# Expert stages: the first expert's 64 places gathered alone in plain float32, the other places in pieces between the first experts' products

**Profiler page.** One profiled execution on the slowest core, in us unless ns is written; L12 is line 12 of the kernel. 1 busy time (PEld: TensorE's weight loads), 2 busy tenths in 40 slices (PEclk: granted clock), 3 DMA queues, 4 the chain that ended last, 5 costly groups with the idle time before them and its releaser, 6 DMA issues.

```text
span 3205.7 us, 43344 instructions
## 1 busy us (share of the span) xinstructions
PE 2869.8 (90%) x17606; PEld 2067.1 (64%) x17606; DVE 1459.7 (46%) x3256; ACT 779.5 (24%) x1481; POOL 0.2 (0%) x4
## 2 busy tenths in 40 slices
PE   5999876899899987689999989999999978999998
PEld 4998765799899876679966664333336666333333
DVE  3886445378687443545423332333332532333333
ACT  3331232333333223133223211111101241111010
POOL 0000000000000000000000000000000000000000
PEclk9999787999999977899998878999999988999999
DMA  8776210176577411025421116999995021999997
GB/s 331 280 272 238 79 53 1 53 261 265 193 270 272 174 66 40 1 79 197 179 98 40 53 53 255 427 428 427 427 427 202 31 106 67 384 428 427 427 428 318
DMA packets 71727, 701.80 MB, mean 219 GB/s; under 512 B 8672, under 2 KB 11104, under 8 KB 11232
## 3 DMA queue, kind: packets, MB, share of 16 engines
q1 hardware_dynamic: 71520, 698.91, 54.3%
HBM read 697.84 MB, written 1.05 MB: 218 GB/s over the span
## 4 chain that ended last, share of the span: by engine, by line
PE 49%; DMA 4%; DVE 2%; ACT 2%; issue 1%; DVEq 0%; ACTq 0%; SPq 0%
PE ps L1158 12%; PE ps L761 8%; PE ps L1179 6%; PE ps L1196 4%; DMA ring<-slabs 4%; PE ps L755 3%; PE ps L1374 2%; PE ps L1375 2%; PE ps L1376 2%; PE ps L1128 2%; PE ps L947 1%; DVE x L2649 1%; PE ps L1326 1%; PE ps L915 1%; PE ps L919 1%; PE ps L1167 1%
## 5 line engine op out<-in xcount | busy, mean ns | idle before, releaser
L1374 PE MATMUL ps<-arena_parts 128*128 128x256 f32 x2112 | 604.2, 286 | 24.1 <-DVE arena_parts L2896 24.1
L1375 PE MATMUL ps<-arena_parts 128*128 128x256 f32 x2112 | 600.2, 284 | 0.0
L1376 PE MATMUL ps<-arena_parts,ring_parts 128*128 128x256 f32 x2112 | 599.1, 284 | 0.0
L1158 PE MATMUL ps<-ring,arena 128*64 128x512 f32 x2048 | 472.9, 604 | 4.9 <-ACT arena L1841 4.9
L761 PE MATMUL ps<-h,ring 128*128 128x256 f32 (+1 forms) x1792 | 440.5, 406 | 27.0 <-DVE h L2279 10.0
L1374 PEld LDWEIGHTS ps<-arena_parts 128*128 128x128 f32 x2112 | 404.6, 192 | 25.5 <-issue 25.3
L761 PEld LDWEIGHTS ps<-h,ring 128*128 128x128 f32 x1792 | 357.1, 202 | 93.2 <-issue 11.3
L1376 PEld LDWEIGHTS ps<-arena_parts,ring_parts 128*128 128x128 f32 x2112 | 404.0, 191 | 0.0
L1375 PEld LDWEIGHTS ps<-arena_parts 128*128 128x128 f32 x2112 | 403.1, 191 | 0.3
L2812 DVE TENSOR_TENSOR ring_parts<-ring,arena_parts 128x2048 fp32r<-128x2048 f32 x132 | 299.1, 2289 | 70.0 <-ACT arena_parts L1545 69.9
L1545 ACT CAST arena_parts<-ring 128x2048 fp32r<-128x2048 f32 x132 | 249.1, 1904 | 298.2 <-DMA ring<-slabs 286.2
(11 more groups left out here) (356 smaller groups left out, 2658.0 us busy)
## 6 DMA issues: line engine op xcount, KB each, us to landing
ring<-slabs SPq DMA_DIRECT2D x192, 2048.0 KB, 14.9
ring<-slabs SPq DMA_DIRECT2D x278, 1024.0 KB, 5.3
constants<-const SPq DMA_DIRECT2D x1, 1372.5 KB, 7.3
x<-xT SPq DMA_DIRECT2D x1, 1024.0 KB, 9.7
outT<-x SPq DMA_DIRECT2D x1, 1024.0 KB, 4.7
vectors<-vec SPq DMA_DIRECT2D x1, 747.5 KB, 4.4
ring<-slabs SPq DMA_DIRECT2D x2, 128.0 KB, 3.6
arena<-pos SPq DMA_DIRECT2D x1, 128.0 KB, 7.5
```

Of the source, the lines that this page charges most:

```text
L1158: mm = nc.tensor.matmul(ps[W * hh:W * hh + W, e % 2, :], xe[:, e % 2, 4 * k + c], wt[:, c], start=(k == 0 and c == 0), stop=(k == 1 and c ...
L1374: nc.tensor.matmul(out, w_hi, v_hi, start=start, stop=False, skip_group_check=True)
L1375: nc.tensor.matmul(out, w_hi, v_lo, start=False, stop=False, skip_group_check=True)
L1376: return nc.tensor.matmul(out, w_lo, v_hi, start=False, stop=stop, skip_group_check=True)
```

**Starting point.**

| what | value |
|---|---|
| time, median of 3 runs | 3207.45 us (3206.36 to 3208.13) |
| the profiled execution's own time | 3207.47 us |
| its span in the trace | 3205.7 us |
| TensorE busy | 2869.8 us (90% of the span) |
| VectorE busy | 1459.7 us (46%) |
| ScalarE busy | 779.5 us (24%) |
| granted TensorE clock, mean over the span | 0.927 |
| weights read from HBM | 697.84 MB, mean 218 GB/s |

**Task.**

```python
def hier_moe(h, w_grp, b_grp, w_rt, b_rt, w_up, w_down):      # N_EXPERTS = 32, TOP_K = 2, D_EXPERT = 512
    xt = h.reshape(n_tok, dm)                                  # 272 tokens of 1024
    g_prob = jax.nn.softmax((xt @ w_grp) + b_grp, axis=-1)
    g_gate, g_idx = lax.top_k(g_prob, 1)
    e_logit = ((xt @ w_rt) + b_rt).reshape(n_tok, N_GROUPS, EXPERTS_PER_GROUP)
    e_logit = jnp.take_along_axis(e_logit, g_idx[:, :, None], axis=1)[:, 0]
    e_val, e_idx = lax.top_k(e_logit, TOP_K)
    gate = jax.nn.softmax(e_val, axis=-1) * g_gate
    expert = (g_idx * EXPERTS_PER_GROUP + e_idx).reshape(-1)
    order = jnp.argsort(expert)
    ...
    def expert_block(args):
        xb, e = args
        gate_up = xb @ w_up[e]
        a, u = jnp.split(gate_up, 2, axis=-1)
        return (jax.nn.silu(a) * u) @ w_down[e]
    ...
    y = y_pad.reshape(rows, dm)[dest] * w_sorted[:, None].astype(h.dtype)
    return jnp.zeros_like(xt).at[tok].add(y).reshape(bsz, length, dm)
```

**Change tried.** A product in plain float32 (`gather_first`) gathers places 0 to 63 alone, from a plain copy of the token rows that ScalarE makes in addition (`plain`); ScalarE copies its result straight into the first expert's XE. PM is filled for these 64 places first, then for 64 to 271, then for 272 to 543; all six low parts (`low_rows`) follow the first two fillings. The gather of all places 0 to 271 (the first 64 among them) is moved behind the branch and cut in two halves around the second half of the first expert's up products; the gather of places 272 to 543 is cut into three pieces, around the second half of the second expert's up products and the first expert's down products. On ScalarE the copies of these pieces take turns with the first two experts' activations.

```diff
@@ -1114,13 +1114,25 @@
                 for g in range(6):
                     await_("act", q, "htok", g)
 
-            def gather(q, half, mark_at, wait_at, banks):
+            def gather_first(q):
+
+                pm = part(PM, 3, SLOTS)
+                for t in range(3):
+                    await_("dve", q, "pm0", t)
+                await_("act", q, "plain", 5)
+                for k in range(KC):
+                    for t, (at, size) in enumerate(KT2):
+                        mm = nc.tensor.matmul(ps[:, 6, k * W:k * W + W], view(XS, 3, D)[0:size, t, k * P:(k + 1) * P],
+                                              pm[0:size, t, 0:W].bitcast(F32), start=(t == 0), stop=(t == 2))
+                mark(mm, q, "xs0")
+
+            def gather(q, half, ks, mark_at, wait_at, banks):
 
                 hi, lo, pm = part(HTOK, 3, D), part(HTLO, 3, D), part(PM, 3, SLOTS)
                 for t in range(3):
                     wait_at("dve", q, "pm", half, t)
-                for k in range(KC):
-                    wait_at("dve", q, "lo", 2 + 3 * (k // 4))
+                for k in ks:
+                    wait_at("dve", q, "lo", 5)
                     if k >= 4:
                         wait_at("act", q, "xs", half, k - 4)
                     for t, (at, size) in enumerate(KT2):
@@ -1197,8 +1209,15 @@
                                                   ge[rows64, e % 2], start=True, stop=True)
                         mark2(mm, "add", e, i)
 
+                ready = lambda engine, *key: (await2 if engine == "act" else await_)(engine, *key)
+                sort = lambda half, ks: gather(q, half, ks, mark2, ready, (4, 5, 6, 7))
+                await_("dve", q, "lo", 5)
                 up_part(0, 0)
+                sort(0, range(4))
                 up_part(0, 1)
+                sort(0, range(4, KC))
+                for k in range(4, KC):
+                    await2("act", q, "xs", 0, k)
                 mark2(slot_rows(q), "rows")
                 for e in range(NE):
                     if e + 1 < NE:
@@ -1206,11 +1225,14 @@
                     turn(e)
                     if e == 0:
                         await2("dve", "rows")
-                        gather(q, 1, mark2, lambda engine, *key: (await2 if engine == "act" else await_)(engine, *key),
-                               (4, 5, 6, 7))
+                        sort(1, range(2))
                     if e + 1 < NE:
                         up_part(e + 1, 1)
+                    if e == 0:
+                        sort(1, range(2, 5))
                     down_part(e)
+                    if e == 0:
+                        sort(1, range(5, KC))
                     if e:
                         combine(e - 1)
                 combine(NE - 1)
@@ -1286,8 +1308,7 @@
                         up(k + 1)
                     down(k)
 
-                for k in range(4, KC):
-                    await_("act", q, "xs", 0, k)
+                await_("dve", q, "lo", 5)
                 await2("dve", "gt")
                 for t, (at, size) in enumerate(KT2):
                     mm = nc.tensor.transpose(ps[0:NE, 7, at:at + size], view(GT, 3, NE)[0:size, t], ident[0:size, 0:size])
@@ -1307,7 +1328,7 @@
             def moe_pe(q, l, slab, h_at):
                 route(q, l, h_at)
                 sort_tokens(q, l)
-                gather(q, 0, mark, await_, (6, 7, 0, 1))
+                gather_first(q)
                 await_("dve", q, "ints")
                 most = pe.value_load(most_at, min_val=0, max_val=T2)
                 with pe.If(most > W):
@@ -1820,10 +1841,10 @@
                 await_("act", q, "hon0", KC - 1)
                 mark(nc.scalar.activation(sq[:], sq[:], ACT.Exp, scale=-0.5), q, "hon")
 
-            def take_sorted(q, half, mark_at, wait_at, banks):
+            def take_sorted(q, half, ks, mark_at, wait_at, banks):
 
                 xs = view(XS, KC, SLOTS + W)
-                for k in range(KC):
+                for k in ks:
                     wait_at("pe", q, "xs", half, k)
                     if half == 1 and k == 0:
                         await_("dve", q, "xpad")
@@ -1853,13 +1874,21 @@
                         await2("pe", "add", e - 2, 3)
                     mark2(nc.scalar.copy(ysb[:, e % 2], ps[:, 3, :]), "ysb", e)
 
-                await_("act", q, "xs", 0, KC - 1)
-                gather(0)
+                sort = lambda half, ks: take_sorted(q, half, ks, mark2, await2, (4, 5, 6, 7))
+                await_("pe", q, "xs0")
+                mark2(nc.scalar.copy(view(XE, 2, KC, W)[:, 0], ps[:, 6, :].rearrange("p (k n) -> p k n", k=KC)), "xe", 0)
+                nc.scalar.preload_act_table_set("silu_and_others")
+                sort(0, range(KC))
+                await2("act", q, "xs", 0, KC - 1)
                 gather(1)
                 silu_e(0)
-                take_sorted(q, 1, mark2, await2, (4, 5, 6, 7))
+                sort(1, range(5))
+                silu_e(1)
+                take_y(0)
+                sort(1, range(5, KC))
                 await2("act", q, "xs", 1, KC - 1)
-                for e in range(NE):
+                gather(2)
+                for e in range(1, NE):
                     if e + 2 < NE:
                         gather(e + 2)
                     if e + 1 < NE:
@@ -1875,6 +1904,11 @@
                     size = KT2[t][1]
                     await_("pe", q, "htok", g)
                     mark(nc.scalar.copy(hi[0:size, t, 4 * half * P:4 * (half + 1) * P], ps[0:size, g, :]), q, "htok", g)
+                for g in range(6):
+                    half, t = divmod(g, 3)
+                    size = KT2[t][1]
+                    mark(nc.scalar.copy(view(XS, 3, D)[0:size, t, 4 * half * P:4 * (half + 1) * P], ps[0:size, g, :]),
+                         q, "plain", g)
                 await_("dve", q, "gx")
                 mark(nc.scalar.activation(view(GEXP, 12), view(GEXP, 12), ACT.Exp), q, "gexp")
                 await_("dve", q, "pair")
@@ -1917,7 +1951,6 @@
 
             def moe_act(q, l):
                 route(q, l)
-                take_sorted(q, 0, mark, await_, (6, 7, 0, 1))
                 await_("dve", q, "ints")
                 most = act.value_load(most_at, min_val=0, max_val=T2)
                 with act.If(most > W):
@@ -2543,22 +2576,25 @@
 
                 half, t = divmod(g, 3)
                 size = KT2[t][1]
-                await_("act", q, "htok", g)
+                await_("act", q, "plain", g)
                 cut = slice(4 * half * P, 4 * (half + 1) * P)
                 mark(nc.vector.tensor_tensor(part(HTLO, 3, D)[0:size, t, cut], ps[0:size, g, :],
                                              part(HTOK, 3, D)[0:size, t, cut].bitcast(F32), ALU.subtract), q, "lo", g)
 
-            def place(q, half):
-
-                io = cst("iota", half * T2, T2)
+            def place(q, a, b, *key):
+
+                io = cst("iota", a, b - a)
                 for t, (at, size) in enumerate(KT2):
                     slot = view(SLOT, 3, 2)[0:size, t]
-                    pm = part(PM, 3, SLOTS)[0:size, t, half * T2:(half + 1) * T2]
-                    mark(nc.vector.tensor_scalar(pm, io[0:size], slot[:, 0:1], None, ALU.is_equal), q, "p2", half, t)
-                    await_("dve", q, "p2", half, t)
+                    pm = part(PM, 3, SLOTS)[0:size, t, a:b]
+                    mark(nc.vector.tensor_scalar(pm, io[0:size], slot[:, 0:1], None, ALU.is_equal), q, "p2", a, t)
+                for t, (at, size) in enumerate(KT2):
+                    slot = view(SLOT, 3, 2)[0:size, t]
+                    pm = part(PM, 3, SLOTS)[0:size, t, a:b]
+                    await_("dve", q, "p2", a, t)
                     mark(nc.vector.scalar_tensor_tensor(out=pm, in0=io[0:size], scalar=slot[:, 1:2],
                                                         in1=pm.bitcast(F32),
-                                                        op0=ALU.is_equal, op1=ALU.add), q, "pm", half, t)
+                                                        op0=ALU.is_equal, op1=ALU.add), q, *key, t)
 
             def sort_tokens(q, l):
                 m3, oh = view(MM, 3, NE), view(OH, 3, 2, NE)
@@ -2567,8 +2603,6 @@
                 pr, prq = view(PRD, 3, 2, NE), view(PRQ, 3, 2, NE)
                 over3 = lambda v: v.rearrange("p (a n) -> p a n", a=1).to_broadcast([P, 3, NE])
                 over2 = lambda v: v.rearrange("p t (a n) -> p t a n", a=1).to_broadcast([P, 3, 2, NE])
-                for g in range(3):
-                    low_rows(q, g)
                 await_("pe", q, "count")
                 mark(nc.vector.tensor_tensor_scan(starts, ones[:, 0:NE], cnt, 0.0, ALU.mult, ALU.add), q, "ends")
                 mark(nc.vector.tensor_reduce(view(CNT + NE, 1), cnt, X_AXIS, ALU.max), q, "most")
@@ -2591,8 +2625,9 @@
                 await_("dve", q, "prq")
                 mark(nc.vector.tensor_reduce(view(SLQ, 3, 2), prq, X_AXIS, ALU.add), q, "slots")
```

(8 more changed lines are left out.)

**After the run.** About level: a run takes 0.19% more time than it did.

The kernel after takes 3210.9 us (median of 18 runs, 3204.08 to 3219.78), the kernel before 3206.57 us (median of 18 runs, 3199.96 to 3211.35). The ratio is 1.0019, with a 95% interval of 1.0010 to 1.0028: a little slower, by 0.19%. (The two medians lie only 4.3 us apart; the interval belongs to the ratio.) The runs of one kernel scatter over more than 10 us, and much of that lies outside the expert stages: in the eight traces of this document the first expert stage begins between 1897.0 and 1908.8 us, and two traces of one and the same kernel begin it 9.2 us apart while their stages agree within 0.2 us. So the two stages are compared by their own length here: from VectorE's first product of a stage to its last additions into x. That is 525.9 and 522.6 us before, 529.4 and 526.7 us after, 3.5 and 4.1 us more.

What follows compares the result with a forecast made beforehand. Each expert stage was taken as bound by its weight stream, its end set by the largest corrected release. Terms summing to +3.4 us moved that 0.4 us later per stage, 0.8 for both: no change, 3208 us, range 3197 to 3218.

Steps and rivals of the forecast that it cites:

- the new limit: Third expert's first half sets the stage's end: 2729.2 against 2728.8 us before, from the second expert's later half.
- the sum: Terms added at the third expert's first half, one stage: +3.4 us; stage's end 0.4 us later, 0.8 for both.
- two other courses: Clock at 1.2 GHz through the first four pieces: 3215 us (slower 0.23); rising before first expert's product: 3202 (faster 0.27).
- The earlier first release: First pair of slabs leaves some 8 us earlier, but the change takes no work from TensorE.
- The mis-sized term: First float32 gather on TensorE: 24 products, 48 records at 1.2 GHz, +10.7 us a stage.
- placing 64 columns: Between L2557 and TensorE's start, 64 instead of 272 columns are placed: -1.5 of 2.65 us.
- the hand-over to the first expert: Hand-over without the branch: 2.3 to 0.9 us, -1.4.
- the first large gather at 2.4 GHz: The first gather runs behind products that raise the clock: 15.7 to 9.1 us, -6.6.
- the wait for ScalarE's copies ahead of the slot rows: New wait for the copies ahead of the slot rows: 0.5 us, estimated from the 2.3 us hand-over.
- the wait for the third expert's tokens: New wait: third expert's tokens are cut out only after the last piece is copied, 1.7 us.

Runs made afterwards that it cites:

- the second pair sent another 4.7 us earlier: Kernel after, with the gather of places 0 to 271 in one piece behind both halves of the first expert's up products; 3210.38 us, ratio 1.0005.

**Why the prediction held, and which of its terms was mis-sized.**

**The main cause.** The end of an expert stage follows the end of its weight stream, and the stream runs without a gap, at 427 GB/s, from one release on: the moment at which TensorE has used the slabs whose place the next pair needs. The change puts 13.3 us of float32 products in front of the first expert and takes no gathering away, so the third expert's first half ends 79.1 us after the stage's start instead of 73.1. That makes it the limiting release, 3.0 us later than the one that limited before (54.6 against 51.6 us, after subtracting 4.9 us for every pair sent by then). The stages became 3.5 and 4.1 us longer, the kernel 0.19% slower (interval 0.10 to 0.28%). With the float32 gather computed twice the stages grew by another 13.0 and 13.3 us, all that was added (the 13.0 once 1.7 us of a lower clock at the end of after's first stage are taken out). Of the second stage's 4.1 us about 1 us lies behind the limiting release: in the kernel after TensorE waited 1.4 us for the last pair of slabs there, in the kernel before not at all. Why that pair came later is not shown.

**The method was right.** The prediction took each release's time less 4.9 us for every pair already sent and let the largest value set the end. It named the third expert's first half as the new limit, against the second expert's later half before. Over eight traces the time from the limiting release, so corrected, to the stage's end stayed within 0.6 us in the first stage and 1.0 us in the second, while the limits differed by 16 and 20 us. TensorE's own work, 14.7 us an expert and so as long as three pairs of slabs, does not set the end: with the second gather alone cut into pieces the third expert's first half ended 4.1 and 2.2 us later than before, and the stages changed by only +1.2 us (once 1.7 us of a lower clock at the end of the first stage before are taken out) and -0.7 us.

**The time came out in the range with room to spare, not because the sum was exact.** The sum gave 0.4 us a stage and 0.8 us in all; the stages grew by 3.5 and 4.1 us, 7.6 us in all. The forecast of 3208 us, range 3197 to 3218, holds the measured 3210.9 us because both are small beside that range. Neither of the two other courses that the prediction priced came: the first half of the large gather ran at 2.4 GHz (4.54 us; 7.8 us were named for 1.2 GHz), and the clock did not rise ahead of the first expert's products (0.50 through the float32 gather).

**The earlier first release was worth nothing, as forecast.** It came 6.1 us earlier (37.2 instead of 43.3 us after the start; 8 were forecast). With the second pair sent another 4.7 us earlier, the second stage's length changed by 0.4 us. The DMA only stands longer later on: from 47 to 57 us after the stage's start its share is 0.18, against 0.46 in the kernel after.

**The mis-sized term is the float32 gather.** The sum for the third expert's first half gave +3.4 us; measured, it is +6.0 us in the second stage. Its terms, forecast and measured: placing 64 columns -1.5 and -1.3; the gather +10.7 and +13.3; the hand-over to the first expert -1.4 and -1.6; the first large gather at 2.4 GHz -6.6 and -6.6; the wait for ScalarE's copies ahead of the slot rows (the small products that spread places and gates) +0.5 and +0.7; the wait for the third expert's tokens +1.7 and +1.75. Two small terms were not in the sum: the first expert's products at a clock that rises earlier (9.45 instead of 10.1 us, -0.7), and about +0.4 in the products behind them. The gather's price was taken from a product that streams up to 128 moving columns (0.124 us a record at 2.4 GHz) and set, for the gather's fewer columns, at 0.22 us a record at 1.2 GHz, somewhat less than twice as much; it took 0.278, more than twice as much. Groups of the kernel after in the second stage, by form: line, engine, out<-in, count, then busy us, mean ns of one, and idle time before:

```profile
L1125 PE MATMUL ps<-arena_parts,arena 128*128 128x64 f32 x32 | 8.9, 435 | 0.0
L1125 PEld LDWEIGHTS ps<-arena_parts,arena 128*128 128x128 f32 x32 | 7.4, 322 | 0.9
...
L1125 PEld LDWEIGHTS ps<-arena_parts,arena 16*128 16x128 f32 x16 | 4.0, 306 | 4.2 <-issue 3.4
```

Weight loading was busy for 11.4 of the gather's 13.3 us (7.4 + 4.0): the token rows stand in the array and only 64 columns pass, so the loads fill most of the stretch, and a load of 16 rows takes nearly as long as one of 128. That the loads set the pace is read from these busy times; no run varies them alone. The Trainium skill, on its page "TensorE: Matmul & The Clock Gate", section "LDWEIGHTS (loading the stationary operand)", says that a load takes its time by columns, whatever the number of rows. With that rule the trace agrees (306 and 322 ns). An estimate from its figure, columns / 1.2 ns, is 107 ns for a load of 128 columns; the records here show three times that in float32 at 1.2 GHz, and the measurement decides.

**The wait before the third expert is real.** It was forecast at 1.7 us and measured at 1.75 us. With the third expert's tokens cut out before the second gather's pieces, the second stage fell by 1.9 us.

**Cutting the second gather alone would have been about neutral.** Without the float32 gather, the pieces changed the stages by +1.2 and -0.7 us (0.9993 of the time before, 0.9984 to 1.0003). In both, TensorE's clock fell behind the wait for the third expert's tokens, and took back 1.7 us. Only the second stage went the way expected, and that by luck: there the clock rose earlier in the first expert's products (5.11 instead of 6.67 us for their first half).

**What stays open.** With only half of the float32 gather, the second stage was 6.9 us shorter than after's, as expected (6.7 us), but the first was not shorter: a stop of 1.95 us and stretches at 1.2 GHz held its limit at 56.1 us, in both traces. What causes the stop is not shown. Of the time behind the limiting release, 0.5 us of the first stage's growth and 1 us of the second's are not part of the sum.

**What to carry to other kernels.**

Where a ring of buffers is full at a stage's start and the stream behind it is the limit, work out every release's time less the transfer time already spent by then: the largest one sets the end, and an earlier first release gains nothing. An additional small product that starts the pipeline early has to be paid on the same engine before that release; when few columns pass, price it from a row with the same kind of weight loads and not by its columns, and at the clock that the rows show there. When runs scatter by more than the effect, compare the changed stage's own length in the traces.

**What the runs showed of the hardware.**

- 26.6 us of float32 products with 64 moving columns ran at a granted clock of 0.50 (1.2 GHz) throughout, in the kernel with the gather computed twice (a record lasted 421 ns at the median, as in the single gather, and overlapped the next). Within the up products of 512 columns that follow the clock rose to 2.4 GHz: in the kernel after, second stage, the first 16 records took 5.87 us, the next 16, behind half of the large gather, 3.58 us.
- A wait of about 1.75 us did not always cost the clock. Ahead of the third expert's first half it was followed by 3.65 us in the kernel after (granted clock 1.00), by 5.35 us with the pieces alone (0.68 on the mean), and by 6.58 us in the first stage with half of the first gather (0.50 from 1980 to 1985 us).
- With half of the first gather TensorE stopped for 1.95 us behind the first record past the branch, in the first stage of both traces. In both traces an instruction transfer of 16 KB began behind the start of that record and ended within the stop (1932.3 to 1933.5 us in the first). But in the kernel after one began 0.3 us behind the start of the same products, too, with no stop; and the profile's count of such transfers, 146 against 145 before and after, is also 146 with the gather computed twice, which has no stop. The Trainium skill, on its page "Runtime: NRT & Kernel Launch", section "Instruction fetch mechanics", says that a taken branch breaks the sequential prefetch, and that execution stalls until the target is fetched where it is not in the two pages already held. That would fit the stop, but no run here shows it to be the cause.
